# Kernel: one gather of paired u and v rows in place of two gathers, in a ring of eight pairs

## The chip, the cores and the metric

The kernel runs on one Trainium2 chip, on all 8 cores. Each core works for 64 of the 512 tokens. The metric is device time in microseconds, that of the slowest core: the median of the runs shown.

## What is computed

A block of a transformer: two attention branches, an output projection, and then a PEER layer, a mixture of 16,384 experts that are one vector pair each. The part around the change, cut from the reference:

```python
q = jnp.einsum('bsd,dp->bsp', h, w_query).reshape(b, s, PEER_HEADS, 2, PEER_HALF)
scores = jnp.einsum('bshcp,hcnp->bshcn', q, sub_keys).astype(jnp.float32)
s1, i1 = lax.top_k(scores[..., 0, :], PEER_TOPK)
s2, i2 = lax.top_k(scores[..., 1, :], PEER_TOPK)
...
top, pos = lax.top_k(cand, PEER_TOPK)
eidx = jnp.take_along_axis(cidx, pos, axis=-1)
gate = jax.nn.softmax(top, axis=-1).astype(h.dtype)
...
u = jnp.take(u_table, ib, axis=0)
a = jax.nn.gelu(jnp.einsum('btd,bthkd->bthk', hb, u), approximate=False)
vsel = jnp.take(v_table, ib, axis=0)
return jnp.einsum('bthk,bthkd->btd', gb * a, vsel)
```

There are 8 heads with 16 experts each, so a token needs 128 rows of u and 128 rows of v. A row has 1,024 float32 numbers, 4 KB.

## The kernel before

The first half projects, normalizes and runs the two attentions. Its weights stream through four slots of 2 MB, `ring` (16 KB on each of 128 partitions), issued on SP (L335). The last four items of the stream are the query weights query0 to query3, and they fill all four slots.

The PEER layer has its 64 tokens twice on the 128 partitions: the upper half of the partitions takes other heads than the lower half. A *unit* is one expert for each partition, so there are ROUNDS x TOPK = 64 units in four rounds of 16. For a unit i the steps are:

- POOL gathers the 128 u rows and the 128 v rows that `chosen[:, i]` names, in `gather(table, i)` (L375, issue at L383), with table 0 for u and 1 for v. They go to `expert_rows(table, i % 8)`: eight places for u in the slots of query0 and query1, eight for v in those of query2 and query3 (DEEP = 8). The loop (L388) issues u of unit i and then v of unit i - 4 (LEAD = 4).
- DVE multiplies the u rows with h2 and sums (L1332), which signals `dotted`.
- ACT applies the Gelu (L1017) and scales a diagonal matrix of gates with it (L1022, a helper of L785), which signals `weighed`.
- PE multiplies that matrix with the v rows and adds to bank 7 (L775), which signals `summed`. Four matmuls make a unit, since a float32 product passes twice.

Before the rooms of the ring can be used, the query weights in them must be done with: the first eight u gathers wait on the count of query products `pq_mm`, units 0 to 3 for the first and 4 to 7 for the second, and the first eight v gathers for the third and fourth. Later a u gather waits until the dot product of the unit eight before it is done (`dotted`), and a v gather until its matmuls are (`summed`). POOL issues in the order written, so what waits there holds all behind it.

The expert numbers come from `route(k)` on DVE (L1285), which picks the top 16 and signals `numbered`; later it needs an exponential of ACT (`pick_exp`, L1003). Rounds 1, 2 and 3 are routed on DVE ahead of the dot products of units 0, 8 and 22 (ROUTED_AT). The queries are copied out by ACT (L992, shown as L785) and turned into scores by PE (L725, L738). After the last unit DVE adds bank 7 to x2 (L1335), and SP stores the output (L348).

The kernel function at the end prepares the inputs; `u` and `v` are two tables of 16,384 x 1,024 there.

Of the kernel before, what the change touches and what calls it, by code (L numbers as in the profile page):

```python
# [23 lines left out]
D = 1024  # L24
# [17 lines left out]
KEYS, TOPK, PEER_HEADS = 128, 16, 8  # L42
# [3 lines left out]
ROUNDS = GH  # L46
UNITS = ROUNDS * TOPK
DEEP = 8
LEAD = 4
DIAGS = 8  # L50
LOG_EXP_TABLES = "natural_log_exp_and_others"

# [17 lines left out]
RING = 4  # L70
# [12 lines left out]
ITEM = {name: n for n, (name, _) in enumerate(STREAM)}  # L83
# [21 lines left out]
def program(nc, dram, out):  # L105
# [5 lines left out]
    def sem(name):  # L111
        return nc.alloc_semaphore(name)
# [5 lines left out]
    ring = []  # L118
# [33 lines left out]
    uv = squares[:].rearrange("p n t -> p (n t)").rearrange("p (c n) -> p c n", c=RC)  # L152
# [48 lines left out]
    chosen = sb("chosen", [P, UNITS], U32)  # L201
    gate, dots, gelu = (region_b[:, k:k + UNITS] for k in range(6 * HALF, 6 * HALF + 3 * UNITS, UNITS))

    def expert_rows(table, k):

        return ring[(ITEM["query0"] + 2 * table + k // 4) % RING][:, (k % 4) * D:(k % 4 + 1) * D]

    wide_bank = [stack.enter_context(nc.psum_tensor(f"wide_bank{b}", [P, 2 * T], F32)) for b in range(4)]
    bank = [wide_bank[b // 2][:, (b % 2) * T:(b % 2 + 1) * T] for b in range(8)]
# [37 lines left out]
    pq_mm, pq_out, pqT_mm, pqT_out, score_mm, score_out = (sem(n) for n in (  # L247
        "pq_mm", "pq_out", "pqT_mm", "pqT_out", "score_mm", "score_out"))
    shifted, pick_exp, numbered, gated = (sem(n) for n in ("shifted", "pick_exp", "numbered", "gated"))
    u_in, v_in = [sem(f"u_in{r}") for r in range(DEEP)], [sem(f"v_in{r}") for r in range(DEEP)]  # L250
    dotted, gelued, weighed, summed, finished = (sem(n) for n in ("dotted", "gelued", "weighed", "summed", "finished"))
    dve_inner, act_inner = sem("dve_inner"), sem("act_inner")

# [63 lines left out]
    with stack, nc.Block() as block:  # L317
# [33 lines left out]
        @block.gpsimd  # L351
        def _(pool):

            for n, (room, value) in enumerate(((relb[BUCKETS:BUCKETS + 1, :], NEG), (eps[:], EPS), (ones[:], 1.0),
                                               (cq[OWN:P, P:2 * P], 0.0))):
                nc.gpsimd.memset(room, value).then_inc(filled, 1)
                pool.wait_ge(filled, n + 1)

            chain = Chain(pool, pool_step)
            for c in range(DC):  # L360
                pool.wait_ge(x_in[c * IN_PARTS // DC], 16)
                x = ring[0][:, c * T:(c + 1) * T]
                chain(nc.gpsimd.tensor_tensor(x_sq[:] if c else x_sum[:], x, x, ALU.mult))  # L363
                if c:
                    ins = nc.gpsimd.tensor_tensor(x_sum[:], x_sum[:], x_sq[:], ALU.add)  # L365
                    if c < DC - 1:
                        chain(ins)
            ins.then_inc(x_summed, 1)

            pool.wait_ge(row_out, 16)  # L370
            source = bass.AP(by_distance.tensor, 0, [[1, OWN], [BIAS_LEN, DA_HEADS], [1, T]])
            for m in range(2):
                pool.dma_start(bias[m * OWN:(m + 1) * OWN, :, :], source).then_inc(bias_in, 16)

            def gather(table, i):  # L375
                if table == 0 and i % TOPK == 0:
                    pool.wait_ge(numbered, i // TOPK + 1)
                if i < DEEP:

                    pool.wait_ge(pq_mm, 2 * table + i // 4 + 1)  # L380
                else:
                    pool.wait_ge((dotted, summed)[table], i - DEEP + 1)
                nc.gpsimd.indirect_dma_start(  # L383
                    expert_rows(table, i % DEEP), None, dram["uv"[table]][:, :],
                    bass.IndirectOffsetOnAxis(ap=chosen[:, i:i + 1], axis=0)
                ).then_inc((u_in, v_in)[table][i % DEEP], 16)

            for i in range(UNITS + LEAD):  # L388
                if i < UNITS:
                    gather(0, i)  # L390
                if i >= LEAD:
                    gather(1, i - LEAD)

        @block.tensor
        def _(pe):
# [374 lines left out]

            for i in range(UNITS):
                pe.wait_ge(weighed, i + 1)
                pe.wait_ge(v_in[i % DEEP], 16 * (i // DEEP + 1))
                for g in range(2):
                    last = mm(bank[7][g * OWN:(g + 1) * OWN, :], weighted_eye[:, i % DIAGS, :],  # L775
                              expert_rows(1, i % DEEP)[:, g * HALF:(g + 1) * HALF], start=(i == 0),
                              stop=(i == UNITS - 1))
                last.then_inc(summed, 1)
# [247 lines left out]
        def _(dve):  # L1026
            v = nc.vector
# [298 lines left out]
            for i in range(UNITS):  # L1326
                if i in ROUTED_AT:
                    route(ROUTED_AT[i])
                dve.wait_ge(u_in[i % DEEP], 16 * (i // DEEP + 1))
                if i >= 1:  # L1330
                    dve.wait_ge(dotted, i)
                v.tensor_tensor_reduce(product, expert_rows(0, i % DEEP), h2_rows, 1.0, 0.0, ALU.mult,  # L1332
                                       ALU.add, dots[:, i:i + 1]).then_inc(dotted, 1)
# [117 lines left out]
```

## Time and profile before

| what | us |
|---|---|
| median of 3 runs (471.42 to 472.0) | 471.44 |
| the profiled execution | 471.21 |
| its span, slowest core (core 3) | 469.3 |
| busy in it: PE / DVE / ACT / POOL | 340.1 / 211.6 / 145.7 / 144.2 |
| data moved by DMA | 125.06 MB, mean 266 GB/s |

The page describes the slowest core. The span goes from its first to its last instruction; the execution's own time has a little around it. Busy shares are means over stages that differ, so a stage is read by its windows. The DMA share is the mean busy share of the core's 16 DMA engines. A gather's row on POOL is the time for issuing it, and its landing comes much later.

### The profile page before, as it was taken

What the parts mean: (1) busy time and instruction counts of PE and PEld (TensorE: products, weight loads), DVE (VectorE), ACT (ScalarE), POOL (GpSimd) and SP (SyncE); (2) the same over time, 40 slices, a digit from 0 to 9 for tenths busy, and PEclk for the clock granted to TensorE, in tenths of its full rate; (3) what the DMA queues carried; (4) which work ended last, traced back from release to release, by engine and by line L of the source; (5) the groups of instructions that cost most, each with busy time, mean ns of one, the idle gap of its engine ahead of it and who ended that gap; (6) DMA issues with size and microseconds to landing.
All of it is one profiled execution on the core that took longest, in us unless ns stands there. A gap on an engine that the chain in (4) does not pass through costs nothing.

```text
span 469.3 us, 4419 instructions; the slowest of 8 cores (449.9 to 469.3 us)
## 1 busy us (share of the span) xinstructions
PE 340.1 (72%) x1550; PEld 161.9 (34%) x1550; DVE 211.6 (45%) x439; ACT 145.7 (31%) x330; POOL 144.2 (31%) x153
## 2 busy tenths in 40 slices
PE   0799999999899999998882353444566545656566
PEld 0376677766355367665451100100101100101111
DVE  2941542233757640021295473954773334344351
ACT  3441742452559232150220341332132111221220
POOL 2971000000000000000027173476375666655420
PEclk9999999999799999999998575665555565555567
DMA  8999969654962741679969699599999999999992
GB/s 219 288 343 305 293 176 271 213 182 148 299 200 68 290 180 43 233 285 319 328 242 303 222 288 362 172 301 335 329 334 332 342 304 310 322 328 310 334 388 118
DMA packets 24600, 125.06 MB, mean 266 GB/s; under 512 B 2783, under 2 KB 2911, under 8 KB 21124
## 3 DMA queue, kind: packets, MB, share of 16 engines
q0 software_dynamic: 18720, 68.17, 44.2%
q1 hardware_dynamic: 5420, 55.39, 36.8%
q10 hardware_dynamic: 440, 1.24, 0.9%
q8 instruction: 12, 0.20, 0.2%
q14 instruction: 8, 0.07, 0.1%
HBM read 124.52 MB, written 0.27 MB: 266 GB/s over the span
## 4 chain that ended last, share of the span: by engine, by line
PE 40%; DMA 26%; POOL 12%; DVE 8%; issue 6%; another core or an unknown queue 5%; ACT 1%; SPq 0%; POOLq 0%; DVEq 0%; ACTq 0%
DMA ring<-in_v,chosen 11%; PE wide_bank L403 11%; PE wide_bank L425 8%; POOL ring L383 7%; DMA ring<-in_u,chosen 7%; DMA ring<-in_w 6%; DVE region_c L1332 3%; PE wide_bank L624 3%; PE wide_bank L432 3%; PE wide_bank L775 2%; POOL x_sum L365 2%; POOL x_sq L363 2%; DMA ring<-in_xT 2%; PE wide_bank L471 2%
## 5 line engine op out<-in xcount | busy, mean ns | idle before, releaser
L775 PE MATMUL wide_bank<-ring,region_c 128*64 128x512 f32 x256 | 112.8, 981 | 90.0 <-issue 40.7
L383 POOL DMA_INDIRECT ring<-in_u,chosen x64 | 60.2, 940 | 246.9 <-DVE chosen L1312 205.8
L1332 DVE CUSTOM_DVE_ANT_0 region_c<-ring,wide_bank 128x1024 f32<-128x1024 f32 x64 | 78.1, 1221 | 82.8 <-issue 41.8
L775 PEld LDWEIGHTS wide_bank<-ring,region_c 128*64 128x64 f32 x256 | 19.9, 192 | 182.3 <-issue 145.1
L425 PE MATMUL wide_bank<-x_part,w_part 128*128 128x512 f32 x264 | 66.5, 404 | 15.7 <-DVE x_part L1107 14.4
L383 POOL DMA_INDIRECT ring<-in_v,chosen x64 | 60.0, 938 | 48.9 <-PE wide_bank L775 18.8
L425 PEld LDWEIGHTS wide_bank<-x_part,w_part 128*128 128x128 f32 x264 | 48.9, 191 | 31.4 <-issue 14.3
L1017 ACT ACTIVATE region_b<-region_b,small 128x1 f32<-128x1 f32 x64 | 18.9, 295 | 126.9 <-DVE region_b L1332 77.5
L1033 DVE TENSOR_TENSOR w_part<-ring,w_part 128x1024 fp32r<-128x1024 f32 x11 | 15.6, 1419 | 44.5 <-ACT w_part L785 44.3
L403 PE MATMUL wide_bank<-ring,region_b 128*64 128x256 f32 x256 | 29.6, 381 | 2.3 <-DMA ring<-in_w 2.2
L403 PEld LDWEIGHTS wide_bank<-ring,region_b 128*64 128x64 f32 x256 | 17.8, 137 | 12.5 <-DMA ring<-in_w 2.7
L403 PE MATMUL wide_bank<-ring,hoT 128*64 128x256 f32 x192 | 21.9, 381 | 0.0
L813 ACT ACTIVATE squares<-wide_bank 128x512 f32<-128x512 f32 x18 | 10.7, 593 | 32.6 <-PE wide_bank L425 24.1
L785 ACT ACTIVATE w_part<-ring 128x1024 fp32r<-128x1024 f32 x11 | 11.6, 1058 | 18.2 <-DMA ring<-in_w 18.2
L403 PEld LDWEIGHTS wide_bank<-ring,hoT 128*64 128x64 f32 x192 | 13.5, 137 | 8.7 <-issue 2.6
L432 PE MATMUL wide_bank<-ckv_part,uk_part 128*128 128x512 f32 x48 | 14.0, 438 | 2.3 <-issue 2.3
L624 PE MATMUL wide_bank<-weightT,ring 128*128 128x256 f32 x64 | 14.5, 379 | 0.0
L1107 DVE SCALAR_TENSOR_TENSOR x_part<-ring,consts,x_part 128x512 fp32r<-128x512 f32 x8 | 11.8, 1536 | 1.5 <-ACT x_part L785 1.5
L624 PEld LDWEIGHTS wide_bank<-weightT,ring 128*128 128x128 f32 x64 | 11.8, 190 | 1.4
L432 PEld LDWEIGHTS wide_bank<-ckv_part,uk_part 128*128 128x128 f32 x48 | 9.4, 206 | 8.2 <-issue 5.6
L725 PE MATMUL wide_bank<-consts,region_a 128*128 128x128 f32 x8 | 2.0, 334 | 13.8 <-ACT region_a L785 13.8
L1236 DVE TENSOR_TENSOR logits<-wide_bank,rtotal 128x512 f32<-128x512 f32 x1 | 0.7, 691 | 24.8 <-PE wide_bank L649 24.8
(235 smaller groups left out, 387.1 us busy)
## 6 DMA issues: line engine op xcount, KB each, us to landing
ring<-in_w SPq DMA_DIRECT2D x18, 2048.0 KB, 14.6
ring<-in_w SPq DMA_DIRECT2D x2, 1536.0 KB, 9.9
ring<-in_w SPq DMA_DIRECT2D x2, 1152.0 KB, 7.8
ring<-in_w SPq DMA_DIRECT2D x4, 512.0 KB, 11.5
ring<-in_xT SPq DMA_DIRECT2D x4, 512.0 KB, 9.8
ring<-in_xtok SPq DMA_DIRECT2D x1, 2048.0 KB, 10.4
region_a<-in_w SPq DMA_DIRECT2D x1, 2048.0 KB, 7.5
bias<-by_distance POOLq DMA_DIRECT2D x2, 512.0 KB, 19.2
```

Source lines behind the costliest of these rows:

```text
L383: nc.gpsimd.indirect_dma_start(expert_rows(table, i % DEEP), None, dram["uv"[table]][:, :], bass.IndirectOffsetOnAxis(ap=chosen[:, i:i + 1 ...
L403: ins = mm(dest[g * OWN:(g + 1) * OWN, col:col + width], left(c, g), right[:, c, g * width:(g + 1) * width], start=(first and c == order[0 ...
L425: last = mm(dest, w_part[k % 2][a][:, c * P:(c + 1) * P], x_part[b][:, c, :], start=(c == 0 and n == 0), stop=(c == DC - 1 and n == 2))
L432: last = mm(dest, uk_part[a][:, c, col:col + P], ckv_part[b][c], start=(c == 0 and n == 0), stop=(c == RC - 1 and n == 2))
L624: last = mm(dest[:, k * 256:(k + 1) * 256], x_tok[:, b, c * P:(c + 1) * P], weightT[:, b, :], start=(b == 0), stop=(b == TB - 1))
L775: last = mm(bank[7][g * OWN:(g + 1) * OWN, :], weighted_eye[:, i % DIAGS, :], expert_rows(1, i % DEEP)[:, g * HALF:(g + 1) * HALF], start= ...
L785: return nc.scalar.activation(dest, source, ACT.Copy, scale=scale)
L813: nc.scalar.activation(squares[:, n % 4, :], source, ACT.Square).then_inc(k_sq, 1)
L1017: nc.scalar.activation(gelu[:, i:i + 1], dots[:, i:i + 1], ACT.Gelu, scale=small[:, 6:7]).then_inc(gelued, 1)
L1033: v.tensor_tensor(w_part[k % 2][1][:], key_weights(k), w_part[k % 2][0][:].bitcast(F32), ALU.subtract).then_inc(w_lo, 1)
L1107: v.scalar_tensor_tensor(x_part[1][:, c, :], ring[0][:, c * T:(c + 1) * T], gain(G_ATTN + c), x_part[0][:, c, :].bitcast(F32), ALU.mult, A ...
L1332: v.tensor_tensor_reduce(product, expert_rows(0, i % DEEP), h2_rows, 1.0, 0.0, ALU.mult, ALU.add, dots[:, i:i + 1]).then_inc(dotted, 1)
```

## The change

The two tables are put side by side on the host, as `experts` of 16,384 x 2,048, so that a row of 8 KB holds u and v of one expert. One gather a unit brings both, to `pair_rows(i % 8)`: two pairs lie in each of the four slots, and `expert_rows` picks the half. There are 64 gathers in place of 128. For the first eight the room is free after query product i // 2 + 1; a later one waits for `summed` of the unit eight before it. `dotted` holds no gather any more, and the lead of u over v is gone. One semaphore for each of the eight pairs, `rows_in`, takes the place of `u_in` and `v_in`, and both DVE and PE wait for it.

```diff
-LEAD = 4
...
+    def pair_rows(k):
+
+        return ring[(ITEM["query0"] + k // 2) % RING][:, (k % 2) * 2 * D:(k % 2 + 1) * 2 * D]
+
     def expert_rows(table, k):
 
-        return ring[(ITEM["query0"] + 2 * table + k // 4) % RING][:, (k % 4) * D:(k % 4 + 1) * D]
+        return pair_rows(k)[:, table * D:(table + 1) * D]
...
-            def gather(table, i):
-                if table == 0 and i % TOPK == 0:
+            for i in range(UNITS):
+                if i % TOPK == 0:
                     pool.wait_ge(numbered, i // TOPK + 1)
                 if i < DEEP:
-
-                    pool.wait_ge(pq_mm, 2 * table + i // 4 + 1)
+                    pool.wait_ge(pq_mm, i // 2 + 1)
                 else:
-                    pool.wait_ge((dotted, summed)[table], i - DEEP + 1)
+                    pool.wait_ge(summed, i - DEEP + 1)
                 nc.gpsimd.indirect_dma_start(
-                    expert_rows(table, i % DEEP), None, dram["uv"[table]][:, :],
+                    pair_rows(i % DEEP), None, dram["experts"][:, :],
                     bass.IndirectOffsetOnAxis(ap=chosen[:, i:i + 1], axis=0)
-                ).then_inc((u_in, v_in)[table][i % DEEP], 16)
-
-            for i in range(UNITS + LEAD):
-                if i < UNITS:
-                    gather(0, i)
-                if i >= LEAD:
-                    gather(1, i - LEAD)
+                ).then_inc(rows_in[i % DEEP], 16)
...
-                pe.wait_ge(v_in[i % DEEP], 16 * (i // DEEP + 1))
+                pe.wait_ge(rows_in[i % DEEP], 16 * (i // DEEP + 1))
...
-                dve.wait_ge(u_in[i % DEEP], 16 * (i // DEEP + 1))
+                dve.wait_ge(rows_in[i % DEEP], 16 * (i // DEEP + 1))
...
-              "rel_bias": a["rel_bias"], "u": a["peer_u"][0], "v": a["peer_v"][0]}
+              "rel_bias": a["rel_bias"], "experts": np.concatenate([a["peer_u"][0], a["peer_v"][0]], axis=1)}
```

On POOL, from the first gather on, the kernel before has this order; `ring2` and `ring3` are the slots of query0 and query1, `ring0` and `ring1` those of query2 and query3:

```order
L383 DMA ring2<-in_u,chosen 128x1024 [waits pq_mm,numbered]
L383 DMA ring2<-in_u,chosen 128x1024 [waits pq_mm] x3
L383 DMA ring3<-in_u,chosen 128x1024 [waits pq_mm]
L383 DMA ring0<-in_v,chosen 128x1024 [waits pq_mm]
L383 DMA ring3<-in_u,chosen 128x1024 [waits pq_mm]
L383 DMA ring0<-in_v,chosen 128x1024 [waits pq_mm]
L383 DMA ring3<-in_u,chosen 128x1024 [waits pq_mm]
L383 DMA ring0<-in_v,chosen 128x1024 [waits pq_mm]
L383 DMA ring3<-in_u,chosen 128x1024 [waits pq_mm]
L383 DMA ring0<-in_v,chosen 128x1024 [waits pq_mm]
L383 DMA ring2<-in_u,chosen 128x1024 [waits dotted]
L383 DMA ring1<-in_v,chosen 128x1024 [waits pq_mm]
```

Twelve gathers of 128 x 1,024 stand ahead of the first that waits for a dot product. In the changed kernel the same place on POOL reads:

```order
L385 DMA ring2<-in_experts,chosen 128x2048 [waits pq_mm,numbered]
L385 DMA ring2<-in_experts,chosen 128x2048 [waits pq_mm]
L385 DMA ring3<-in_experts,chosen 128x2048 [waits pq_mm] x2
L385 DMA ring0<-in_experts,chosen 128x2048 [waits pq_mm] x2
L385 DMA ring1<-in_experts,chosen 128x2048 [waits pq_mm] x2
L385 DMA ring2<-in_experts,chosen 128x2048 [waits summed] x2
```

Eight gathers of 128 x 2,048 stand ahead of the first wait for a unit's end, and that wait is for the matmuls (`summed`).

## Rows read from the trace of the kernel before

**Rows 1.** The view of the cores: span, granted TensorE clock.

```profile
core 2: 461.9 us, clock 0.793
core 3: 469.3 us, clock 0.792
...
die 1 (median of its cores): 453.2 us, clock 0.794
```

**Rows 2.** The page's 40 slices: the DMA row, in tenths.

```profile
DMA  8999969654962741679969699599999999999992
```

**Rows 3.** The page's chain that ended last, by line.

```profile
DMA ring<-in_v,chosen 11%; PE wide_bank L403 11%; PE wide_bank L425 8%; POOL ring L383 7%; DMA ring<-in_u,chosen 7%; DMA ring<-in_w 6%; DVE region_c L1332 3%; PE wide_bank L624 3%; PE wide_bank L432 3%; PE wide_bank L775 2%; POOL x_sum L365 2%; POOL x_sq L363 2%; DMA ring<-in_xT 2%; PE wide_bank L471 2%
```

**Rows 4.** Timeline, POOL, core 3: start, us, instruction [idle before it <- releaser].

```profile
242.66 1.03 POOL L383 DMA_INDIRECT ring<-in_u,chosen  x1 [205.76 <-DVE chosen L1312]
...
256.18 0.94 POOL L383 DMA_INDIRECT ring<-in_v,chosen  x1 [0.27 <-issue]
267.24 0.93 POOL L383 DMA_INDIRECT ring<-in_u,chosen  x1 [10.13 <-DVE region_b L1332]
...
298.28 0.94 POOL L383 DMA_INDIRECT ring<-in_u,chosen  x1 [11.92 <-DVE region_b L1332]
```

**Rows 5.** Windows, cores 0 and 3: busy of PE, PEld, DVE, ACT, POOL; clock, DMA share, GB/s.

```profile
315.00:420.00 105.00, 61.15 (x128) 9.95 (x124) 47.94 (x95) 22.18 (x66) 64.86 (x69) 0.53 1.00 329
...
315.00:420.00 105.00, 59.98 (x124) 9.93 (x124) 47.68 (x100) 22.70 (x65) 64.65 (x69) 0.52 1.00 327
```

**Rows 6.** Windows, core 3, around the holes and at the end.

```profile
262.00:274.00 12.00, 6.32 (x24) 1.92 (x24) 9.10 (x17) 5.30 (x15) 5.41 (x6) 0.65 0.58 189
290.00:294.00 4.00, 0.00 (x0) 0.00 (x0) 3.16 (x10) 1.50 (x2) 0.00 (x0) 0.50 1.02 416
294.00:302.00 8.00, 3.73 (x12) 1.04 (x12) 7.29 (x15) 2.23 (x8) 2.91 (x4) 0.55 0.33 104
456.00:464.00 8.00, 6.79 (x22) 1.48 (x20) 2.46 (x4) 1.28 (x4) 0.00 (x0) 0.65 0.51 207
```

**Rows 7.** Timeline, ACT, copy of the fourth query product: core 3, then core 4.

```profile
260.56 0.47 ACT L785 ACTIVATE region_a<-wide_bank,small 128x256 f32<-128x256 f32 x1 [14.42 <-remote]
...
240.33 0.47 ACT L785 ACTIVATE region_a<-wide_bank,small 128x256 f32<-128x256 f32 x1 [3.24 <-PE wide_bank L403]
```

**Rows 8.** The chain of waits in order of time, core 3, its end.

```profile
452.00 12.89 DMA ring<-in_v,chosen
...
465.02 1.09 PE wide_bank L775 x4
```

**Rows 9.** Timeline, core 3: unit 0 from dot product to products, and unit 8's.

```profile
265.75 1.21 DVE L1332 CUSTOM_DVE_ANT_0 region_c<-ring,wide_bank 128x1024 f32<-128x1024 f32 x1
...
267.12 1.22 DVE L1332 CUSTOM_DVE_ANT_0 region_c<-ring,wide_bank 128x1024 f32<-128x1024 f32 x1
...
267.74 5.20 PE L775 MATMUL wide_bank<-ring,region_c 128*64 128x512 f32 x16 [4.37 <-ACT region_c L785]
...
298.27 4.24 PE L775 MATMUL wide_bank<-ring,region_c 128*64 128x512 f32 x12 [9.51 <-ACT region_c L785]
```

**Rows 10.** Windows in the weight loads: core 0, then core 3.

```profile
24.00:36.00 12.00, 11.81 (x49) 8.62 (x49) 5.73 (x5) 5.29 (x10) 9.06 (x7) 1.00 1.00 370
210.00:220.00 10.00, 8.86 (x76) 5.32 (x76) 2.19 (x6) 1.45 (x5) 0.00 (x0) 1.00 1.00 338
...
24.00:36.00 12.00, 11.82 (x52) 9.23 (x51) 5.29 (x8) 4.93 (x10) 8.79 (x7) 1.00 0.98 343
210.00:220.00 10.00, 8.82 (x78) 5.37 (x76) 1.69 (x4) 0.77 (x2) 0.00 (x0) 1.00 0.99 297
```

**Rows 11.** The page's DMA queues: packets, MB, share of 16 engines' span.

```profile
q0 software_dynamic: 18720, 68.17, 44.2%
q1 hardware_dynamic: 5420, 55.39, 36.8%
```

**Rows 12.** Timeline, PE, core 3: the fourth query product.

```profile
245.54 3.62 PE L403 MATMUL wide_bank<-ring,region_b 128*64 128x256 f32 x32
```

More of the change, by code:

```diff
@@ L249, in program @@
     shifted, pick_exp, numbered, gated = (sem(n) for n in ("shifted", "pick_exp", "numbered", "gated"))
-    u_in, v_in = [sem(f"u_in{r}") for r in range(DEEP)], [sem(f"v_in{r}") for r in range(DEEP)]
+    rows_in = [sem(f"rows_in{r}") for r in range(DEEP)]
     dotted, gelued, weighed, summed, finished = (sem(n) for n in ("dotted", "gelued", "weighed", "summed", "finished"))
```

## The prediction

> **What bounds the kernel now.** I read the cores first, then the page's slices, then the chain, then windows of the last half. The run lasts as long as core 3, 469.3 us; the next is core 2 with 461.9, and die 1 stands at 453.2 in the median [rows 1]. The profiled execution took 471.21 us, 1.9 more than its span, and 0.2 under the median of 471.44. The gather phase is the last half: from the first gather's issue at 242.66 [rows 4] to the last landing at 464.89 [rows 8]. It moves 128 gathers of 128 rows of 4 KB, 67.1 MB. In the slices the DMA digit stands at 9 nearly throughout it [rows 2], and the chain's largest pieces are landings of v and u rows and POOL's issues [rows 3]. Over 105 us in the middle, DMA share is 1.00 on cores 0 and 3 and they move 329 and 327 GB/s, while PE is busy for some 60 of the 105 us, DVE for 48 and POOL for 65 [rows 5]. So in steady state the transfers bound, and 67.1 MB at 329 GB/s is 204 us of the 221 from 243.9 (start of data, about 1.2 us after the first issue) to 464.9.
>
> The missing 17 us are holes: on core 3 the share is 0.58 in the 12 us from 262 and 0.33 in the 8 us from 294; that is 12 x 0.42 = 5.0 us and 8 x 0.67 = 5.4 us, 10.4 in all [rows 6]. Most of the rest is the tail, where the last transfers run out (share 0.51 over the 8 us from 456, 3.9 us) [rows 6]. Both holes stand behind a routing on DVE. POOL's rows say why: after the gather at 256.18 it waits 10.13 us for the first dot product, and before 298.28 another 11.92 us [rows 4]. At the first of them it has issued u0 to u7 and v0 to v3, twelve gathers or 6.3 MB; u8 wants a dot product, and v4 to v7 are queued behind u8 on the same engine although their room is free. Ahead of the first dot product stands a wait of ACT that no engine ends in the profile: 14.42 us on core 3, against 3.24 on core 4 at the same instruction, where PE ends it [rows 7]. On core 3 it begins at 246.14, 3.5 us after the first gather.
>
> **Issue.** 128 gathers become 64. A gather holds POOL for 0.94 us with 0.27 between two [rows 4]. One of 8 KB rows costs the same if the rows count (0.94), or twice (1.88) if the bytes do. I take 0.94, since the row count is what stays. Either is covered: a unit's 1.05 MB takes 3.2 us at 329 GB/s, and even at 2.15 us a piece the first eight are issued at 488 GB/s. Worth 0 on the path. The waits on the query products are no later than now: pairs 0 to 3 need the first two, which are done when the first gather goes; pairs 6 and 7 need the fourth, as v4 to v7 do now. Pair 6 would be the seventh issue, six times 1.21 us after 242.66, at 249.9, and the fourth product leaves PE at 249.2 [rows 12].
>
> **Holes.** The cover in front of a routing grows from 12 gathers to 8 pairs, that is 16 gathers' worth: 2.1 MB more, 6.4 us at 329 GB/s. It counts once over both holes: up to the end of the second routing 16 pairs may be issued, 32 halves, against u0 to u15 and v0 to v11, 28: again four halves more. Against it, a pair is freed by the product with the v half and not by the dot product. At the second hole u16 goes at 298.28, when the dot product is done; the first products on PE start at 298.27, twelve take 4.24 us, so four take 1.4 and pair 16 goes 1.4 us later [rows 4, 9]. 10.4 - 6.4 + 1.4 = 5.4 us of hole remain: gain 5.0. Part of this returns, because other cores lose what this one takes: around its holes core 3 itself ran at 416 GB/s [rows 6], 26% over 329, while others paused. I take 26% off: **gain 3.7 us**. Bounds: 0 (all returned) to 10.4 (both holes closed).
>
> **Rate.** No gather of 8 KB rows exists in this trace. The nearest rows from below are the gathers of 4 KB, 329 GB/s. From above there are the weight loads, mostly of 16 KB per partition, with the DMA busy: core 0 moved 370 and 338 GB/s, core 3 343 at share 0.98 and 297 at 0.99 [rows 10]. Corrected for share these are 354 on average on core 0 and 325 on core 3, 339.5 together, 3.2% over the gathers. 8 KB rows lie between, so I take half, 1.6% of 204 us: **gain 3.3 us**. Against any gain speak the page's queue totals: q0, the gathers, moved 68.17 MB in 44.2% of the span, 329 GB/s; q1, mostly larger packets, 55.39 MB in 36.8%, 321 GB/s [rows 11]. Bounds: core 3's 325, a loss of 2 us, and core 0's 354, a gain of 14.
>
> The trace has consecutive gathers overlapping, with the DMA share at 1.00. The Trainium skill (DMA: Bandwidth & Descriptors, Anatomy of one DMA) fits one transfer as about 2.0 us fixed plus the bytes over 436 GB/s; were the fixed part paid in series, 64 fewer would give back an estimated 128 us. By the row at 1.00 it is hidden here, and the sum does without it.
>
> **Tail.** The last landing is now followed at once by products on PE: 464.89, PE at 465.02 [rows 8]. With pairs, u63 lands together with v63, so DVE, ACT and the weighted diagonal stand between. Rows of unit 0 show that path: the dot product starts at 265.75 and PE at 267.74 [rows 9]. **Cost 2.0 us**, bounds 1.5 and 2.5. Nothing covers it.
>
> **Steady state.** Dot products on DVE take 1.37 us a unit (265.75 to 267.12) [rows 9] and PE is busy for 60 of 105 us [rows 5], against 3.2 us of transfer a unit. A pair is held about 4 us from landing to freed; with eight, six are under way, 6.3 MB or 19 us. The third routing (DVE, at unit 22) left no hole, the share over 315 to 420 being 1.00 [rows 5]; six pairs cover it too. Cost 0; without that cover each us that it outlasts would be a us of hole. The dot product now waits for both halves, but in the steady state units still arrive one per 3.2 us.
>
> **Sum.** 471.21 - 3.7 - 3.3 + 2.0 = 466.2; with the 0.2 to the median, **466.4 us**.
>
> **Rivals.**
> A, bigger rows pay in full. Core 0's 354 GB/s holds: 471.2 - 3.7 - 14 + 2.0 + 0.2 = 455.7. For it: the one core's rows; against it: the queue totals. Chance 0.12.
>
> B, the hidden wait of ACT grows (slower). Place: the copy of the fourth query product, 3.5 us after the first gather, on die 0. Each pair puts twice the bytes behind it. It ended 17.9 us after the first gather (242.66 to 260.56) [rows 4, 7], before the twelve gathers can have drained (6.3 MB are 19 us), so it may be tied to what is in the queues. Every us that it grows delays the first dot product, and after the 8 pairs are drained (243.9 + 25.5 = 269.4, when pair 8 would just arrive) it is a us of hole. Growth in proportion to the bytes queued, 16 to 12, is 4.8 us, which takes the forecast to 471.2; doubled it is 14.4 and 480.8. It decides from 4.9 us on; midway, 9.6 us, gives 476.0. Against: the wait of core 4 at this place is PE's alone, with the same gathers behind it. The skill (same page, Queues, rings and completion order) says that each DMA engine alternates between queues packet by packet, and that a semaphore write lands only after every earlier write of its engine; by that rule larger packets lengthen such a wait. Chance 0.20.
>
> C, shared memory takes all back. In the middle all is one rate; if filled holes only slow the neighbours and rows bring no rate, only the tail is left: 471.4 + 2.0 = 473.4. Against: no two cores' holes must coincide for it. Chance 0.08.
>
> D, the change doesn't do what it says: an 8 KB row is cut into two 4 KB packets. Then the rate stays, 466.4 + 3.3 = 469.7. Chance 0.08.
>
> **How the numbers follow.** The forecast, 0.52. A difference under 0.2% (0.9 us) can't be told from none. Faster by more: the forecast 0.52, A 0.12, D 0.05: 0.69. Slower: B 0.15, C 0.08: 0.23. The same: the rest of B 0.05 and of D 0.03: 0.08. The forecast's own range is 460 to 471. The range reaches nearly to A and well into B: 456 to 479.
>
> **What would show it.** The q0 packets about halve, and 64 gathers of about 0.94 us. ACT's unexplained wait on die 0 still 11 to 15 us; if over 19, B. The holes on core 3 together 5 us, not 10. The mid-stretch rate 334 GB/s: 354 would be A, 329 C or D. PE starts about 2 us after the last landing. It is wrong if core 3 isn't limited by transfers any more, or if a new wait of POOL on the v products leaves the share under 0.95 between 315 and 420.

## The result and the profile after

The changed kernel takes 453.16 us in the median of 6 runs. Against the kernel before, run beside it, the ratio is 0.960, with a 95% interval from 0.956 to 0.964, so it is about 4% or 18 to 20 us faster. One of the six took 487.16 us, with the cores of one die at a lower clock; such runs enter no ratio here and no time of the experiments below. Forecast were 466.4 us and a range of 456 to 479: the direction was right, the size nearly four times too small, and the time lies below the range. The profiled execution took 455.70 us.

The cores of the profile after (span and granted clock) answer to [rows 1]:

```profile
core 3: 453.8 us, clock 0.791
core 4: 453.0 us, clock 0.808
...
die 0 (median of its cores): 448.5 us, clock 0.797
die 1 (median of its cores): 448.2 us, clock 0.801
```

Die 0 was 8.4 us longer than die 1 before (461.6 and 453.2); now the two are level. Core 3 is still the slowest, and its span fell by 15.5 us. The page's slices, its packets, its queues and the chain answer to [rows 2, 3, 11]:

```profile
DMA  7999976746691922499995999999999999999992
...
DMA packets 15384, 125.06 MB, mean 276 GB/s; under 512 B 1759, under 2 KB 1887, under 8 KB 3716
...
q0 software_dynamic: 9504, 68.16, 44.6%
q1 hardware_dynamic: 5420, 55.39, 37.1%
...
DMA ring<-in_experts,chosen 30%; PE wide_bank L399 10%; PE wide_bank L421 9%; DMA ring<-in_w 7%; PE wide_bank L771 4%; PE wide_bank L620 3%; PE wide_bank L428 3%; DVE region_c L1328 2%; POOL ring L385 2%; POOL x_sum L368 2%; POOL x_sq L366 2%; DMA ring<-in_xT 2%; PE wide_bank L467 2%; PE wide_bank L466 2%; PE wide_bank L445 2%
```

The software queue's packets fell from 18,720 to 9,504 for the same bytes, so an 8 KB row does travel as one packet. The chain is led by landings alone, with POOL at 2%.

The windows of core 3 answer to [rows 5, 6]: busy of PE, PEld, DVE, ACT and POOL, then PE's clock, the DMA share and GB/s.

```profile
262.00:274.00 12.00, 6.92 (x20) 1.11 (x16) 5.21 (x10) 2.29 (x8) 5.13 (x6) 0.66 0.98 325
294.00:302.00 8.00, 4.30 (x12) 0.51 (x8) 3.34 (x5) 1.28 (x4) 2.99 (x4) 0.69 1.00 345
315.00:420.00 105.00, 61.06 (x134) 10.32 (x136) 50.58 (x104) 24.38 (x71) 31.25 (x34) 0.54 0.99 336
```

The stretches that had shares of 0.58 and 0.33 have 0.98 and 1.00: the holes are closed, both in full. The middle runs at 336 GB/s on core 3, 327 before. ACT's copy of the fourth query product, and POOL's gathers around it, answer to [rows 7, 4]:

```profile
250.87 0.47 ACT L781 ACTIVATE region_a<-wide_bank,small 128x256 f32<-128x256 f32 x1 [5.52 <-remote]
```

```profile
241.77 1.03 POOL L385 DMA_INDIRECT ring<-in_experts,chosen  x1 [205.10 <-DVE chosen L1308]
...
248.06 0.94 POOL L385 DMA_INDIRECT ring<-in_experts,chosen  x1 [0.27 <-issue]
251.10 1.00 POOL L385 DMA_INDIRECT ring<-in_experts,chosen  x1 [2.10 <-remote]
252.37 0.93 POOL L385 DMA_INDIRECT ring<-in_experts,chosen  x1 [0.27 <-issue]
260.30 0.94 POOL L385 DMA_INDIRECT ring<-in_experts,chosen  x1 [7.00 <-PE wide_bank L771]
```

ACT waits 5.52 us where it waited 14.42. POOL issued six gathers back to back, up to 249.0, and then waits itself for the fourth query product, 2.10 us. It goes on at 251.10, right when ACT does. So both wait for the same signal of PE, which came 9 us after the first gather and 2 us after POOL had stopped. Most of what the six gathers bring was still to come then, since by 251 only 2.0 MB of their 6.3 had moved (225 GB/s over 9 us):

```profile
242.00:251.00 9.00, 6.06 (x50) 3.36 (x45) 8.48 (x34) 1.37 (x4) 5.65 (x6) 0.85 0.70 225
```

On DVE, the routing of round 2 from its first row to its last, and the first dot product:

```profile
273.62 0.48 DVE L1268 MAX8 top<-region_a 128x8 f32<-128x128 f32 x2
...
283.24 1.23 DVE L1316 TENSOR_TENSOR late_eyes<-consts,region_b 128x1024 f32<-128x1024 f32 x1
...
256.06 1.21 DVE L1328 CUSTOM_DVE_ANT_0 region_c<-ring,wide_bank 128x1024 f32<-128x1024 f32 x1
```

It takes 10.8 us, and no wait in it is without an engine that ends it. The first dot product starts 14.3 us after the first gather, 23.1 before. In the kernel before the same routing had looked like this, which I had not read closely enough:

```profile
276.50 0.48 DVE L1272 MAX8 top<-region_a 128x8 f32<-128x128 f32 x2
...
282.63 0.18 DVE L1295 CAST top_f<-top_i 128x32 f32<-128x32 uint32 x1 [3.15 <-remote]
...
284.81 0.43 DVE L1272 MAX8 best<-region_a 128x8 f32<-128x256 f32 x1 [1.68 <-remote]
...
288.46 0.09 DVE L1276 MATCH_VALUE_LOAD region_a<-best,region_a 128x8 f32 x1 [1.69 <-remote]
...
290.64 0.43 DVE L1278 MAX8 best<-region_a 128x8 f32<-128x256 f32 x1 [1.69 <-remote]
...
295.14 1.23 DVE L1320 TENSOR_TENSOR late_eyes<-consts,region_b 128x1024 f32<-128x1024 f32 x1
```

That is 19.9 us, of which four waits whose end the profile doesn't explain ("remote") make 8.2; one more of 1.03, put down to DVE itself, makes up the rest of the difference. They stand in the middle of a chain of operations of DVE that wait only for DVE's own.

These waits begin late. POOL issued 16 gathers in a row from 267.24 [rows 4], and the first of the waits starts at 279.48, 12.2 us into them. The routing of round 1 on the same core ran inside the first row of twelve gathers (242.66 to 257.12), and none of its rows has such a wait from the first to the one that signals `numbered`:

```profile
244.11 0.48 DVE L1272 MAX8 top<-region_a 128x8 f32<-128x128 f32 x2
...
252.93 0.18 DVE L1312 SCALAR_TENSOR_TENSOR chosen<-region_b 128x16 uint32<-128x16 f32 x1
```

The end of the chain answers to [rows 8]:

```profile
427.98 18.80 DMA ring<-in_experts,chosen
...
446.81 1.22 DVE region_c L1328
...
448.80 1.84 PE wide_bank L771 x4
```

From the last landing to PE it is now 2.0 us, as forecast. But the end was not as cheap before on all cores. On core 5 of the kernel before, PE closed with this row:

```profile
443.46 6.09 PE L775 MATMUL wide_bank<-ring,region_c 128*64 128x512 f32 x20 [0.54 <-DMA ring<-in_v,chosen]
```

Twenty matmuls, five units, are done in one piece. The last v gathers are alone in the queue and bring half the bytes a unit, so their rows land close together (over the 2 us from 444 the DMA share is 0.43, the last of the data), and PE works off five units one after the other. There the way from the last landing on the chain to the end was 9.5 us, on core 3 4.4. After the change it is 7.2 and 7.0.

### The profile page after: what moved, and what is told of

The parts are those of the page before. It is cut to its first block, busy times and chain, and to the rows that moved or that the text cites. A ratio compares the mean times of both kernels' runs of the same rounds, so it can differ in the third digit from the quotient of the medians.

```text
span 453.8 us, 4355 instructions; the slowest of 8 cores (444.2 to 453.8 us)
## 1 busy us (share of the span) xinstructions
PE 340.1 (75%) x1550; PEld 161.4 (36%) x1550; DVE 211.5 (47%) x439; ACT 145.7 (32%) x330; POOL 84.2 (19%) x89
## 3 DMA queue, kind: packets, MB, share of 16 engines
q0 software_dynamic: 9504, 68.16, 44.6%
## 4 chain that ended last, share of the span: by engine, by line
PE 40%; DMA 38%; DVE 9%; POOL 7%; issue 3%; ACT 2%; another core or an unknown queue 0%; SPq 0%; POOLq 0%; ACTq 0%
DMA ring<-in_experts,chosen 30%; PE wide_bank L399 10%; PE wide_bank L421 9%; DMA ring<-in_w 7%; PE wide_bank L771 4%; PE wide_bank L620 3%; PE wide_bank L428 3%; DVE region_c L1328 2%; POOL ring L385 2%; POOL x_sum L368 2%; POOL x_sq L366 2%; DMA ring<-in_xT 2%; PE wide_bank L467 2%; PE wide_bank L466 2%; PE wide_bank L445 2%
## 5 line engine op out<-in xcount | busy, mean ns | idle before, releaser
L385 POOL DMA_INDIRECT ring<-in_experts,chosen x64 | 60.2, 941 | 332.0 <-DVE chosen L1308 205.1
L771 PEld LDWEIGHTS wide_bank<-ring,region_c 128*64 128x64 f32 x256 | 19.5, 195 | 176.2 <-ACT region_c L781 171.4
L421 PE MATMUL wide_bank<-x_part,w_part 128*128 128x512 f32 x264 | 66.5, 404 | 17.4 <-DVE x_part L1103 15.4
L399 PE MATMUL wide_bank<-ring,region_b 128*64 128x256 f32 x256 | 32.0, 404 | 3.6 <-DMA ring<-in_w 3.5
L809 ACT ACTIVATE squares<-wide_bank 128x512 f32<-128x512 f32 x18 | 10.7, 592 | 28.5 <-PE wide_bank L421 23.2
L399 PEld LDWEIGHTS wide_bank<-ring,hoT 128*64 128x64 f32 x192 | 13.5, 137 | 8.7 <-issue 2.6
L620 PE MATMUL wide_bank<-weightT,ring 128*128 128x256 f32 x64 | 14.5, 379 | 0.0
L428 PE MATMUL wide_bank<-ckv_part,uk_part 128*128 128x512 f32 x48 | 12.7, 407 | 0.0
L781 ACT ACTIVATE region_c<-squares,region_b 128x64 f32<-128x64 f32 x32 | 11.1, 348 | 1.0
L781 ACT ACTIVATE region_c<-late_eyes,region_b 128x64 f32<-128x64 f32 x32 | 11.1, 348 | 1.0
L399 PE MATMUL wide_bank<-ring,logits 128*64 128x256 f32 x96 | 10.8, 381 | 0.0
```

What stands on the lines that cost most here:

```text
L385: nc.gpsimd.indirect_dma_start(pair_rows(i % DEEP), None, dram["experts"][:, :], bass.IndirectOffsetOnAxis(ap=chosen[:, i:i + 1], axis=0)) ...
L399: ins = mm(dest[g * OWN:(g + 1) * OWN, col:col + width], left(c, g), right[:, c, g * width:(g + 1) * width], start=(first and c == order[0 ...
L421: last = mm(dest, w_part[k % 2][a][:, c * P:(c + 1) * P], x_part[b][:, c, :], start=(c == 0 and n == 0), stop=(c == DC - 1 and n == 2))
L428: last = mm(dest, uk_part[a][:, c, col:col + P], ckv_part[b][c], start=(c == 0 and n == 0), stop=(c == RC - 1 and n == 2))
L620: last = mm(dest[:, k * 256:(k + 1) * 256], x_tok[:, b, c * P:(c + 1) * P], weightT[:, b, :], start=(b == 0), stop=(b == TB - 1))
L781: return nc.scalar.activation(dest, source, ACT.Copy, scale=scale)
```

## Experiments

Two lists of numbers help to read them. First, which die has the unexplained waits: in every trace it is one, with all its four cores: die 0 in the kernel before, the change and seven experiments, die 1 in e5, e6, e7 and e8. These four ran on one chip and the other experiments on two further ones. On that one chip the kernel before, run beside them, also had the longer cores on die 1 (by 4 to 9 us in the mean of four), and on the two others on die 0 (by 3 to 10). So the die goes with the chip and not with the kernel. Second, the *gather phase*: a core's span less the start of its first gather (the timeline's first POOL gather), in the mean of a die's four cores. It takes out where in the program the first gather falls, which differs by up to 10 us between cores.

| kernel | ratio to before (95%) | gather phase, die with waits / other, us | back-to-back gathers at the start | ACT's wait, us | middle GB/s |
|---|---|---|---|---|---|
| before | 1 | 225.6 / 217.5 | 12 | 10.8 to 14.5 | 326 to 330 |
| the change | 0.960 (0.956, 0.964) | 211.2 / 210.1 | 6 | 5.2 to 5.5 | 335 to 338 |
| e1_split | 1.002 (0.997, 1.007) | 226.7 / 223.0 | 12 to 16 | 10.8 to 14.5 | 307 to 329 |
| e2_lead0 | 0.993 (0.990, 0.997) | 223.1 / 224.0 | 9 | 9.4 to 10.1 | 316 to 329 |
| e3_deep6 | 0.971 (0.967, 0.974) | 212.2 / 212.9 | 6 | 5.3 to 5.7 | 331 to 337 |
| e4_hold | 1.006 (1.000, 1.012) | 220.8 / 221.0 | (held) | none | 321 to 329 |
| e8_pause | 0.992 (0.987, 0.997) | 221.4 / 221.2 | 3 | none | 326 to 333 |
| e5_dummy | 0.981 (0.972, 0.989) | 219.3 / 214.2 | 12 to 16 | 10.7 to 14.3 | 333 to 335 |
| e6_adjacent | 0.988 (0.980, 0.996) | 222.4 / 217.7 | 12 to 16 | 11.2 to 14.7 | 328 to 331 |
| e9_dummy_pause | 0.981 (0.977, 0.985) | 220.8 / 216.5 | 4 | none | 332 to 335 |
| e10_change_again | 0.961 (0.958, 0.965) | 209.1 / 210.0 | 6 | 5.2 to 6.0 | 338 to 339 |
| e7_tail | 0.958 (0.950, 0.967) | 208.0 / 207.5 | 6 | 5.1 to 5.6 | 336 to 339 |
| e11_tail_again | 0.958 (0.954, 0.962) | 208.2 / 207.1 | 6 | 5.2 to 5.6 | 337 to 340 |

Gathers at the start and ACT's wait are those of the die with waits; the wait holds 3 us of waiting for PE that is there on every core. The other die issued up to 49 gathers in a row and shows no such wait. The middle is 315 to 415 us, lowest and highest of the eight cores.

The kernel before against the change says at once that two things happened: 7.4 us went on the die without waits, and 14.4 on the other.

**Is it the ring or the rows?** Theory C: more bytes in flight before a routing. Theory R: wider and fewer gathers.

Experiment e1_split, on the changed kernel, with the two tables apart again and the waits counting to 32:

```diff
-                nc.gpsimd.indirect_dma_start(
-                    pair_rows(i % DEEP), None, dram["experts"][:, :],
-                    bass.IndirectOffsetOnAxis(ap=chosen[:, i:i + 1], axis=0)
-                ).then_inc(rows_in[i % DEEP], 16)
+                for table in range(2):
+                    nc.gpsimd.indirect_dma_start(
+                        expert_rows(table, i % DEEP), None, dram["uv"[table]][:, :],
+                        bass.IndirectOffsetOnAxis(ap=chosen[:, i:i + 1], axis=0)
+                    ).then_inc(rows_in[i % DEEP], 16)
```

> The changed kernel with its ring of eight pairs, its order and its release, but each pair brought by two gathers of 4 KB rows from two tables (128 gathers, 16 of them ahead of the first wait for a unit). Theory C (cover: the gain comes from 16 halves being in flight before a routing, where 12 were): the share stays at 1.00 from 246 on, the two holes are closed, and the time is 453 to 460, worse than the change only by the rate (327 to 329 GB/s in the middle where the change has 336, 5 us). Theory R (rows: half as many gathers and packets shorten the waits of ACT and DVE that no engine ends, and this closes the holes): ACT's wait is again 11 to 15 us and the routing of round 2 again about 20 us on core 3, and the time is 465 to 475.

Measured: 471.66 us, 1.002. ACT's wait is back at 10.8 to 14.5 us and the routing of round 2 at 16 to 18 us. ACT on core 3:

```profile
252.71 0.47 ACT L782 ACTIVATE region_a<-wide_bank,small 128x256 f32<-128x256 f32 x1 [14.49 <-remote]
```

Nothing of the gain is left, so cover doesn't explain it, and theory C falls as its cause. But this run doesn't show cover to be worth nothing, since the middle is also 8 GB/s slower than in the kernel before (321 and 329 in the mean, 5 us of 204). e6_adjacent, below, has the same ring and the same long waits at 330 GB/s: there the gather phase is 3.2 us shorter than before on the die with waits, and unchanged (217.7 and 217.5) on the other.

Experiment e2_lead0, on the kernel before:

```diff
-LEAD = 4
+LEAD = 0
```

> The kernel before with LEAD = 0: v of a unit is issued right behind its u, so 16 gathers stand ahead of the first wait for a dot product; u is still freed by the dot product and v by the products, and all rows are of 4 KB. Theory C: 454 to 461, holes closed, and like the split pairs or better by up to 2 us since u is freed earlier. Theory R: 466 to 475 with ACT's wait at 11 to 15 us and the routing of round 2 at about 20 us.

Measured: 466.68 us, 0.993, inside the time that R expected. Both waits missed it: ACT's is 9.4 to 10.1 us, not 11 to 15, and the routing of round 2 takes 10.8 us on three cores of die 0 and 12.8 on the fourth, not 20. Here POOL came to its first wait for the fourth query product after 9 gathers, not 12. That was the first hint that the number issued back to back counts. The routing fits it: on core 0 POOL had just paused for 3.61 us, so that only eight gathers in a row fall into it, and it ends in time:

```profile
270.82 0.94 POOL L383 DMA_INDIRECT ring<-in_v,chosen  x1 [3.61 <-remote]
...
279.38 1.22 DVE L1320 TENSOR_TENSOR late_eyes<-consts,region_b 128x1024 f32<-128x1024 f32 x1
```

In every trace in which this routing has waits, the first comes 9.5 us or more into a row of gathers.

Experiment e3_deep6, on the changed kernel:

```diff
-DEEP = 8
+DEEP = 6
```

> The changed kernel with six pairs in the ring, 6.3 MB in flight at most, which is as much as the kernel before had in front of a routing. Theory C: the holes behind the first two routings are back, 8 to 12 us together on core 3, and the time is 461 to 468. Theory R: with 8 KB rows ACT's wait is 5 us and the routing of round 2 is 11 us, so that 6.3 MB (19 us) cover it: holes under 3 us, 453 to 457.

Measured: 455.73 us, 0.971. The waits are those of the change, so the time lies where R put it, but a hole is back behind the second routing, on every core, and one as large behind the third (both within 5 us, at a share of 0.42 to 0.88). Core 3, the second:

```profile
290.00:300.00 10.00, 6.36 (x24) 1.45 (x22) 5.25 (x10) 3.21 (x10) 5.62 (x6) 0.84 0.78 245
```

So the cover does have a price once the waits are short: 1% by the ratios 0.971 and 0.960, 1 to 3 us by the gather phases. Six pairs don't quite span a routing; eight do.

**Where do the waits come from?** Experiment e4_hold, on the kernel before:

```diff
+                if table == 0 and i == 0:
+                    pool.wait_ge(pq_out, ROUNDS)
```

> The kernel before, but POOL holds its first gather until ACT has copied the fourth query product (the instruction that waited 14.42 us). If that wait comes from the gathers in the queues: it falls to the 3.24 us of core 4 on all cores, the first gather goes 7 us later (near 250 on core 3), the first dot product comes near 255 in place of 265.75, the hole behind the first routing is gone (5 us), and the time is 468 to 475. If it has another cause: the wait stays over 10 us, the first gather goes near 261, and the time is 484 to 492.

Measured: 471.51 us, 1.006 (1.000 to 1.012). In the profile ACT's unexplained wait is gone on all cores, and the first dot product of core 3 is at 251.90 where it was at 265.75: the wait comes from the gathers.

```profile
246.06 0.47 ACT L787 ACTIVATE region_a<-wide_bank,small 128x256 f32<-128x256 f32 x1 [3.07 <-PE wide_bank L405]
```

The routing of round 2, whose gathers are untouched, still takes 17.5 to 20.5 us on die 0 and 10.8 on die 1, and the late start costs what the earlier dot product brings.

Experiment e8_pause, on the kernel before, lets three gathers go and stops only then:

```diff
+                if table == 0 and i == 3:
+                    pool.wait_ge(pq_out, ROUNDS)
```

> The kernel before, but POOL stops after three gathers until ACT has copied the fourth query product, so the gathers already on the way stay and only the issuing stops. Theory B (burst: on die 0 the signals of PE and DVE are seen only some 2 to 4 us after POOL stops issuing gathers back to back, so the wait lasts as long as the burst): ACT's wait falls from 14.4 to 3 to 5 us on cores 0 to 3. Theory Q (queue: it lasts until what lies in the DMA queues has drained): three gathers, 1.6 MB, drain in 5 us, so the wait would be 5 to 7 us. Both: the routing of round 2, which has its burst untouched, still takes about 20 us on core 3, and the time is 463 to 471.

Measured: 465.55 us, 0.992 (0.987 to 0.997). Here die 1 has the waits in its routings (19.5 to 23.9 us for round 2). On its core 5, ACT and POOL at the place in question:

```profile
241.07 0.47 ACT L787 ACTIVATE region_a<-wide_bank,small 128x256 f32<-128x256 f32 x1 [3.07 <-PE wide_bank L405]
```

```profile
234.51 1.03 POOL L385 DMA_INDIRECT ring<-in_u,chosen  x1 [197.86 <-DVE chosen L1314]
...
237.17 0.94 POOL L385 DMA_INDIRECT ring<-in_u,chosen  x1 [0.27 <-issue]
241.82 0.93 POOL L385 DMA_INDIRECT ring<-in_u,chosen  x1 [3.70 <-ACT region_a L787]
```

ACT waits 3.07 us, and PE ends it, as on all eight cores. By itself this hardly parts the theories, since the three gathers had nearly landed when PE was done (the DMA share is 0.94 in the us from 240 and 0.56 in the next). Theory Q falls by the change: there the signal came with 4.3 of 6.3 MB still to land. And six pairs are as many bytes as the twelve gathers of the kernel before, where the wait was 14.42 us.

Experiment e5_dummy, on the changed kernel, adds issues without bytes (rows of 64 bytes from a table of zeros, which nothing reads; the waits count to 32):

```diff
+                nc.gpsimd.indirect_dma_start(
+                    small_rows[:, i % DEEP, :], None, dram["small_table"][:, :],
+                    bass.IndirectOffsetOnAxis(ap=chosen[:, i:i + 1], axis=0)
+                ).then_inc(rows_in[i % DEEP], 16)
```

> The changed kernel with a second gather behind each pair's, 128 rows of 64 bytes that nothing uses: POOL issues 128 gathers again, twelve of them before it must wait, while rows stay 8 KB and the bytes grow by under 1%. Theory B: ACT's wait on die 0 grows from 5.5 us to 13 to 16, and the time is 456 to 466 (later first dot product, more of the cover used up). Theory Q or S (size of the packets): the wait stays under 7 us, and the time is 453 to 456. The middle's rate should stay at 333 to 337 GB/s if the size of rows sets it, and fall towards 325 if the number of gathers does.

Measured: 460.18 us, 0.981. On core 5, of the die with waits, ACT, and POOL's first, twelfth and thirteenth gather:

```profile
254.70 0.47 ACT L786 ACTIVATE region_a<-wide_bank,small 128x256 f32<-128x256 f32 x1 [14.17 <-remote]
```

```profile
237.03 1.03 POOL L386 DMA_INDIRECT ring<-in_experts,chosen  x1 [199.19 <-DVE chosen L1313]
...
250.62 0.94 POOL L390 DMA_INDIRECT small_rows<-in_small_table,chosen  x1 [0.27 <-issue]
254.93 0.94 POOL L386 DMA_INDIRECT ring<-in_experts,chosen  x1 [3.37 <-remote]
```

With 8 KB rows and the bytes of the change, the wait is 14.17 us again: it goes with the number of gathers issued in a row. POOL waits for the same signal, and it comes 3.4 us after POOL stopped. The size of the packets is out as a cause. What no run parts is POOL's issuing from all that a gather brings besides its bytes, such as its 128 packets. The routing of round 2 takes 17.3 to 19.5 us on this die, and behind it stands a hole, while the middle keeps its rate:

```profile
290.00:300.00 10.00, 7.56 (x24) 1.83 (x24) 8.99 (x16) 4.21 (x14) 4.06 (x5) 0.71 0.45 164
315.00:415.00 100.00, 56.71 (x126) 9.20 (x124) 48.12 (x100) 22.69 (x65) 63.82 (x68) 0.53 1.00 335
```

Experiment e9_dummy_pause adds to e5_dummy a pause after four issues:

```diff
+                if i == 2:
+                    pool.wait_ge(pq_out, ROUNDS)
```

> The kernel with the unused small gathers, and POOL pausing after four issues until ACT has copied the fourth query product. Theory B: ACT's unexplained wait is gone on both dies (3.2 us), the first dot product comes 12 to 13 us after the first gather everywhere, and the routing of round 2 still takes 17 to 20 us on one die, since its burst stays; if the first wait was most of what the small gathers cost (7 us), the time is 453 to 456, if the routings were, 457 to 461.

Measured: 461.97 us, 0.981, no gain over e5_dummy and just above the 457 to 461 expected if the routings cost most. ACT's unexplained wait is gone, the first dot product is 12.3 to 13.5 us after the first gather, and round 2 takes 17.4 to 21.2 us on die 0, where core 3 has this:

```profile
290.00:300.00 10.00, 4.75 (x16) 1.22 (x16) 9.23 (x17) 2.70 (x9) 1.72 (x2) 0.60 0.56 231
```

So with eight pairs in flight the first wait costs little, since the pairs cover it: in e5_dummy the share on core 5 is 0.94 over the 20 us from 257, about 1 us. The waits in the routing are what opens a hole.

**Where does the rate come from?** Experiment e6_adjacent, on e1_split: 4 KB rows and 128 gathers still, but out of the one table in which u and v lie side by side. DVE makes two lists of row numbers, 2 x and 2 x + 1:

```diff
-                        expert_rows(table, i % DEEP), None, dram["uv"[table]][:, :],
-                        bass.IndirectOffsetOnAxis(ap=chosen[:, i:i + 1], axis=0)
+                        expert_rows(table, i % DEEP), None, dram["experts"].rearrange("n (t d) -> (n t) d", t=2),
+                        bass.IndirectOffsetOnAxis(ap=(even_rows, odd_rows)[table][:, i:i + 1], axis=0)
```

> The split pairs (128 gathers of 4 KB rows in the ring of eight pairs), but u and v rows taken from the one table in which they lie side by side, by two lists of row numbers. If the middle's rate of the change (336 GB/s against about 322 in the split pairs) comes from where the rows lie in memory, it is over 330 here; if from the size of a row, 320 to 326. The waits on die 0 should be those of the split pairs (ACT 14 us) and the time 466 to 474 by both, or 3 to 8 us less in the first case.

Measured: 464.10 us, 0.988 (0.980 to 0.996). The middle of core 4, first of e1_split, then of this:

```profile
315.00:415.00 100.00, 56.66 (x126) 9.33 (x124) 48.22 (x101) 22.68 (x65) 58.07 (x62) 0.53 0.99 324
```

```profile
315.00:415.00 100.00, 55.50 (x126) 9.16 (x124) 49.09 (x104) 22.80 (x66) 65.35 (x69) 0.55 0.99 330
```

By itself this is neither of the two cases: 328 to 331 GB/s on the eight cores. Mean of the eight cores: 321 in e1_split, 330 here, 334 in e5_dummy, 337 in the change. (In e1_split core 3 has only 307, with a hole at a share of 0.96; the other seven make 323.) Taking u and v of the same number out of two tables one right after the other was slow, slower than the 329 of the kernel before with its lead of four units; side by side they give 7 to 9 GB/s back, rows of 8 KB another 4, and leaving out the small gathers another 3.

**The tail.** Experiment e7_tail, on the changed kernel, with u and v also as tables of their own for the last two units:

```diff
+                if i >= UNITS - 2:
+                    continue
...
+            for table in range(2):
+                for i in range(UNITS - 2, UNITS):
+                    pool.wait_ge(summed, i - DEEP + 1)
+                    nc.gpsimd.indirect_dma_start(
+                        expert_rows(table, i % DEEP), None, dram["uv"[table]][:, :],
+                        bass.IndirectOffsetOnAxis(ap=chosen[:, i:i + 1], axis=0)
+                    ).then_inc((rows_in[i % DEEP], last_in[i % 2])[table], 16)
```

> The changed kernel with the last two units gathered as single halves, in the order u62, u63, v62, v63, so that their dot products lie in front of the last landing. The path from the last landing to PE falls from 2.0 to 0.2 us: 451 to 452.5 where the change has 453.2, if the tail is what is left over; no difference if the last landing moves by as much.

Measured: 450.55 us, 0.958 (0.950 to 0.967). That beats the kernel before, but its interval holds the change's ratio. So both ran again on one chip:

> The changed kernel itself, beside the two others on one chip: 0.956 to 0.964 of the kernel before (about 453). By theory B there is one die with ACT's wait at 5.1 to 5.6 us and none on the other, and no waits in the routings, whichever die it is.

> The single halves at the end again, against the change on the same chip. If the tail saves, the ratio to the kernel before lies 0.003 to 0.005 under that of the change (1.5 to 2.5 us), and the span after the last landing is 4.4 us where PE was in time, in place of 7.0. If the end moves by something else (the last landing, other waits), the two are within 0.002.

Measured: 452.39 us and 0.961 (0.958 to 0.965) for the change, 451.01 us and 0.958 (0.954 to 0.962) with the single halves. The ratios differ by 0.0036 as expected and the medians by 1.4 us, but the intervals overlap. In the change ACT's wait was 5.2 to 6.0 us on die 0, where 5.1 to 5.6 was expected; a wait of 5.49 us on core 5 is ended by PE, whose product started late for its weights and took 5.4 us in place of 3.6. In core 5 of the second, the chain ends like this:

```profile
431.26 14.36 DMA ring<-in_v,chosen
...
445.75 1.09 PE wide_bank L784 x4
```

PE follows the landing in 0.13 us, and from it to the end of the span are 4.4 us. The gather phases are 1 to 3 us shorter than those of the change on both dies. I take it for likely that this version is the fastest, and not for shown.

## Why the prediction was wrong

**What bounds** was read rightly: transfers in the middle, and two holes behind routings that make core 3 late. The issue rows, 0.94 us a gather whatever its rows' size, came out (0.94 us in the change). In the chain's line PE's L403 (11%) and L425 (8%), of the first half, stand ahead of POOL's issues (7%), which the text passed over. And it had pair 6 meet no wait for the fourth query product; POOL waited 2.10 us for it.

**Holes: the step that failed.** The sum took 3.7 us; the holes of 10.4 us are gone in full. It held DVE's and ACT's times as they were and only added cover. That term by itself was about right: where the waits stay long and the rate is as before (e6_adjacent), the added cover brings 3.2 us on the die with waits, by one trace each. What it left out closed the holes: the waits inside them shrank, ACT's from 14.42 to 5.52 us, the routing of round 2 from 19.9 to 10.8. The text even said that the first wait begins 3.5 us after the first gather, but not that it ends 3.4 us after the last one of the burst (257.12 and 260.56). The four unexplained waits in the routing, 8.2 us together, were in the trace and in no term.

**Rival B** had the right object and the wrong sign. It made the wait grow with bytes queued, 12 gathers' worth to 16. But POOL stops after six pairs for the fourth query product, so the bytes were the same 6.3 MB, and the wait was 5.52 us in place of 14.42. By e5_dummy it goes with the gathers issued in a row, which the change halves (12 to 6). The rule that DMA engines alternate packet by packet (the Trainium skill, DMA: Bandwidth & Descriptors, Queues, rings and completion order) was drawn on for longer waits behind larger packets; here twice the packet came with 5.5 us, and the same packet with twice the gathers with 14.2, so the trace doesn't bear that use of it out. Nor was the late signal one of a DMA: it was PE's.

**Rate: half as large again, and the mechanism right for part of it.** Forecast 334 GB/s and 3.3 us; measured 335 to 338 against 326 to 330, 8 GB/s or 5 us of 204. Of the 8, wider rows are 4 (330 to 334 in the means). Another 3 come when the small gathers go (334 to 337), which the forecast, made from packet size alone, didn't have. The change again had 338, so steps of 1 or 2 GB/s are within what one kernel varies.

**Tail.** 2.0 us from the last landing to PE on core 3, as forecast. Not foreseen: on six of eight cores of the kernel before PE had five units left at the end (9.4 to 9.9 us from the last landing on the chain to the end, 4.4 on the other two), and the tail there got about 2.5 us shorter. In the sum for the slowest core this doesn't show.

**The sum, with what was measured,** for core 3: first gather 0.9 earlier, holes -10, rate -5, tail +2.6 (4.4 to 7.0), which makes -13.3; the span fell by 15.5. Some 2 us I can't place. Over all cores, the die without waits gained 7.4 us: 5 by the rate and about 2.5 at the end. The other 7 us are those of the die with the waits, which was the one that set the time.

**C** and **D** are out: the rate rose, and q0's packets halved.

Going up the ladder of ratios: before 1, split pairs 1.002, side by side 0.988, 8 KB rows with 128 issues 0.981, 64 issues 0.960. Half the gain comes with the last step, the number of issues; the intervals of the middle steps overlap, so their order of size isn't settled. Not all of that half is the waits: against e5_dummy the gather phase of the change is 8.1 us shorter on the die with waits, but 4.1 on the other, which has none. The rate (334 and 337 GB/s) is 2 us of these, and the rest I can't place.

**Left open:** by what the gathers hold up signals between the other engines, why on one die alone, and what makes it die 0 on one chip and die 1 on another. The wait doesn't simply last until POOL stops. On 35 of the 40 cores that have it at the fourth query product the signal came 1.1 to 3.5 us after POOL had stopped, but on five it came 1 to 6 us before (6.0 on core 0 of e1_split, which issued 16 in a row). And PE's signal was already late with six gathers issued, while DVE's own were late only after 9.5 us of issuing or more. The profile shows only that PE's signal comes late to ACT and POOL alike, and that DVE waits for its own.

## What to carry to other kernels

A wait that the profile ascribes to no engine is a cost with a cause: put it beside what every other engine does at its two ends, POOL's bursts of gathers first, before you hold it constant in a sum. Fewer and wider gathers can be worth it even where POOL has much time to spare, since here the issues cost the other engines time. Compare dies too: the same instruction at 14 us on one and 3 on the other is worth an experiment before a prediction.

## What the runs showed of the hardware

- With indirect gathers issued back to back by POOL, the engines of one die saw semaphores late: the fourth query product's signal came about 9 us after the first gather with bursts of 6, 13 to 14 with 9, 14 to 18 with 12 to 16, and 6.5 where it wasn't late. The other die showed none of it, in any trace, with up to 49 gathers in a row. It was die 0 on two chips and die 1 on a third.
- An indirect gather of 128 rows held POOL for 0.94 us with rows of 4 KB and of 8 KB alike, and for 0.96 with rows of 64 bytes (means of a core).
- A gather of 8 KB rows went as 128 packets of 8 KB: the queue's packets fell by 9,216, which is 64 x 128 and 64 x 16.
- Pairs of rows with the same number out of two tables, gathered one right behind the other, ran at 321 GB/s in the mean of eight cores (323 without the core that has a hole); out of one table side by side at 330; as one row at 337 and 338.
